# A decoder block on eight cores: two stage barriers removed, one chunk of sparse attention in another order, a shorter setup

## The chip, the cores and the metric

One Trainium2 chip, all eight of its cores, one batch element on each, no traffic between them. Cores 0 to 3 and 4 to 7 are its two dies. A core has TensorE (matmuls, PE in the profile), VectorE (DVE), ScalarE (ACT), GpSimd (POOL) and SyncE (SP), which here only issues DMAs. Each engine works off its own instruction list in order and waits on semaphores. The metric is the device time of the slowest core, in microseconds.

## The reference

Per batch element, with S = 4096 tokens of width 1024:

```
u    = rms_norm(x, g_attn);  (dq, dk, dv, nq, k/v x 3 branches, gates) = split(u @ w_in)
mixer A: 4 heads of differential attention, q and k with rope, causal:
         o = softmax(q0 k0') v - lam * softmax(q1 k1') v,
         lam = exp(l0 . l1) - exp(l2 . l3) + 0.2,  y_a = rms_norm(o) * 0.8
mixer B: 8 heads in 2 groups, gated sum of three branches:
         compressed keys (255 blocks of 32, by an MLP),
         the top 16 of 64 blocks by the compressed probabilities,
         a window of 512
h    = x + (sig(mg0) * (y_a @ w_a) + sig(mg1) * (y_b @ w_b)) @ w_out
y    = rms_norm(h + swiglu(rms_norm(h, g_ffn)), g_fin)
```

rope takes sines and cosines of position times 32 frequencies.

## The kernel before

`build_program` lays five stages one behind the other on each core. A stage hands each engine its list; between stages stands `close` (L1779 to L1781): every engine drains, raises `stage_done` and waits until all five have. The stages share one arena of on-chip memory, in which tiles of a later stage lie over tiles of an earlier one.

- **Setup** (`setup_stage`, L112). SyncE loads two tiles of x, positions, frequencies, lambda's vectors and two gains, two more tiles of x, then an identity and two gains that are used only much later (L152 to L154). GpSimd issues the weights of heads 0 and 1. VectorE waits for all five constants (`const_ld`) and makes the angles of the sine and the cosine tables: one product, then ten operations on 128x1024 for each table (L176 to L200). It hands lambda to ScalarE (Exp, L211), TensorE (a spread over partitions, L222) and back (L206). ScalarE makes the tables by `tables`, L216, at slot 3 of the next stage.
- **Differential stage** (`diff_stage`, L314). A list of slots says what each engine does when. The first 35 slots take the 32 token tiles of 128 through norm (ScalarE L545, GpSimd L365 and L367, VectorE L616), transposes (L461), head 0's projection (L492) and rope. Four buffers of x turn round: the load of x(t+4) waits for VectorE's use of x(t). Each four tiles are also stored to `xTn_s`. Behind come the attention steps, exponentials on ScalarE (L538), with the projections of heads 1 to 3 woven in. The last result is transposed by L476, copied and stored to `yaT_s`.
- **Sparse projection** (`nsa_proj_stage`): 32 tiles, 24 matmuls each (L735), rope on VectorE (L626 to L633), evacuations on ScalarE. Then **compression** of the keys.
- **Sparse attention** (`nsa_att_stage`). Queries come in 8 chunks C of 512 tokens. For each chunk and each of 4 head pairs j there are three chains: CMP (compressed), WIN (window), SEL (selected). `nsa_order` writes them into one list of 744 steps. At step k TensorE makes the scores of step k (L1221) and the products with the values of step k-3 (L1253, L1257); ScalarE makes one exponential per step (L1282). A chain gathers in one of two pairs of banks (pair 0 and 1) and is evacuated by VectorE behind its last step (L1295 to L1315); GpSimd adds it up (L1167, L1176). The chain that next uses the pair waits for that. `topk` picks blocks when the four CMP chains of a chunk are done, `selT` transposes the selection, GpSimd copies it beside the queries (L1151) and `qcopy` (L1143) copies the queries. `ybT` transposes a chunk's results (L1274); VectorE copies them (L1332), SyncE stores them. SEL of chunk C runs beside CMP and WIN of chunk C+1. For C = 1 this order is made by `weave`, which deals the chains of both sides out by shares.
- **Tail** (`tail_stage`). Eight groups of 512 tokens: 16 units of 8 gate matmuls (L1544) and 4 branch matmuls (L1548), in three pairs of banks, a unit q waiting for VectorE's product of unit q-3 (L1647, behind ScalarE's sigmoid L1611); then the output projection (L1564), the residual added (L1661), h stored (L1501) and normalised. Three buffers hold x: x(t+3) is loaded (L1472) when h(t) is stored. GpSimd loads W_out and W_down at the tail's start (L1450, L1452). Then the feed-forward part (L1579, L1593).

## Time and profile before

| | |
|---|---|
| timed runs | 3157.05 and 3124.19 us, median 3140.62 |
| profiled execution | 3160.01 us, span of the slowest core (core 3) 3158.5 us |
| spans of all cores | 3110.9 to 3158.5 us, mean granted clock 0.986 (cores 0, 1, 6, 7) and 0.973 to 0.976 (cores 2 to 5) |
| busy, core 3 | TensorE 2933.9 us (93%), ScalarE 1682.3 (53%), VectorE 1191.4 (38%), GpSimd 383.2 (12%) |
| chain of waits by engine | TensorE 68%, ScalarE 20%, DMA 4%, VectorE 4%, issue 3% |
| clock line of the page, 40 slices of 79 us | `PEclk9899999999888999999999999999899999999999` |
| idle at a barrier | SP L1781: TensorE's first gate matmul 4.6 us, projection 2.4 us |

How to read it: a line such as L1544 is one of the program. The chain of waits is followed back from the last instruction to whatever released each step; work that is not on it costs nothing. The granted clock is TensorE's share of its full speed. Of a profile's timeline rows the number in brackets is the idle time before the row and who ended it. In rows of windows stand the stretch, its length, busy us (and instructions) of TensorE, its weight loads, VectorE, ScalarE and GpSimd, then TensorE's granted clock, the DMA engines' share and GB/s.

### The profile page before, as it was taken

The numbers are of one execution on the slowest core, as the hardware profiler recorded it, in microseconds if no ns is written. First come the engines' busy times: TensorE is split into PE (matmuls) and PEld (weight loads), VectorE is DVE, ScalarE is ACT, GpSimd is POOL, SyncE is SP. The second block draws the span as 40 slices with busy tenths as digits, with TensorE's granted clock in tenths as the row PEclk, the third lists the DMA queues.
The fourth block names the chain that finished last, engine by engine and source line by source line (L and its number), as shares of the span: only waits on it lengthen the run. The fifth ranks groups of instructions, "written<-read, shape, count | busy, mean of one in ns | idle before, by whom it ended". The sixth has DMA issues, their size and how long they took to land.

```text
span 3158.5 us, 65286 instructions; the slowest of 8 cores (3110.9 to 3158.5 us)
## 1 busy us (share of the span) xinstructions
PE 2933.9 (93%) x24510; PEld 1610.4 (51%) x24510; DVE 1191.4 (38%) x3098; ACT 1682.3 (53%) x2410; POOL 383.2 (12%) x533
## 2 busy tenths in 40 slices
PE   4699999999999899999999899999799999999999
PEld 2466565656456556555555444444344444444444
DVE  7754646452674443321200444444122222222222
ACT  5688787889333899999999233332211111111111
POOL 3321212110100332221110100000000000000000
PEclk9899999999888999999999999999899999999999
DMA  8875544201911500000020843434533543543531
GB/s 202 220 110 82 97 81 81 60 10 34 98 43 32 86 13 14 13 13 2 8 62 2 160 140 114 145 128 131 181 127 137 178 142 112 187 140 108 189 132 60
DMA packets 165774, 305.94 MB, mean 97 GB/s; under 512 B 84961, under 2 KB 104802, under 8 KB 157154
## 3 DMA queue, kind: packets, MB, share of 16 engines
q1 hardware_dynamic: 74450, 262.60, 25.2%
q0 software_dynamic: 91024, 39.16, 12.7%
q8 instruction: 210, 3.44, 0.4%
q14 instruction: 90, 0.74, 0.1%
HBM read 282.17 MB, written 70.25 MB: 112 GB/s over the span
## 4 chain that ended last, share of the span: by engine, by line
PE 68%; ACT 20%; DMA 4%; DVE 4%; issue 3%; SPq 1%; POOLq 0%; POOL 0%; DVEq 0%; ACTq 0%
PE banks L1579 17%; ACT arena L1282 16%; PE banks L1593 10%; PE banks L1544 7%; PE banks L512 7%; PE banks L735 5%; PE banks L492 4%; PE banks L451 4%; PE banks L1548 3%; PE banks L1564 3%; ACT arena L538 3%; PE banks L1221 3%; DMA arena<-wgu_s 2%; DMA arena<-x 1%; PE banks L1257 1%
## 5 line engine op out<-in xcount | busy, mean ns | idle before, releaser
L1282 ACT ACTIVATE arena<-banks 128x1024 bf16<-128x1024 f32 (+1 forms) x744 | 685.4, 1017 | 32.8 <-PE banks L1229 12.5
L1579 PE MATMUL banks<-arena 128*128 128x512 bf16 x2816 | 614.6, 381 | 24.7 <-DMA arena<-wgu_s 24.7
L538 ACT ACTIVATE arena<-banks 128x1024 bf16<-128x1024 f32 (+1 forms) x544 | 523.1, 1014 | 101.7 <-PE banks L451 99.5
L1579 PEld LDWEIGHTS banks<-arena 128*128 128x128 bf16 x2816 | 276.0, 98 | 360.4 <-issue 32.7
L1221 PE MATMUL banks<-arena 128*128 128x512 bf16 (+5 forms) x1632 | 369.7, 344 | 58.8 <-ACT arena L1282 27.6
L1623 ACT ACTIVATE arena<-banks 128x512 f32<-128x512 f32 x176 | 104.7, 596 | 494.8 <-PE banks L1579 494.8
L512 PE MATMUL banks<-arena 128*128 128x129 bf16 x4224 | 325.8, 221 | 9.5 <-DVE arena L583 9.3
L512 PEld LDWEIGHTS banks<-arena 128*128 128x128 bf16 x4224 | 266.7, 98 | 82.8 <-issue 48.1
L1593 PE MATMUL banks<-arena 128*128 128x512 bf16 x1408 | 305.2, 379 | 0.0
L1671 DVE TENSOR_TENSOR arena<-arena,banks 128x512 bf16<-128x512 f32 x176 | 121.0, 688 | 485.8 <-PE banks L1579 483.7
L1257 PEld LDWEIGHTS banks<-arena 128*128 128x128 bf16 x5424 | 246.6, 97 | 111.6 <-issue 12.4
L1257 PE MATMUL banks<-arena 128*128 128x65 bf16 x5424 | 279.2, 193 | 0.6
L1544 PE MATMUL banks<-arena 128*128 128x512 bf16 x1024 | 243.5, 381 | 5.0 <-SPq L1781 4.6
L492 PE MATMUL banks<-arena 128*128 128x384 bf16 x1024 | 226.3, 335 | 0.4
L1593 PEld LDWEIGHTS banks<-arena 128*128 128x128 bf16 x1408 | 137.7, 98 | 166.2
L451 PE MATMUL banks<-arena 64*128 64x256 bf16 (+1 forms) x2176 | 211.8, 273 | 8.1 <-ACT arena L538 7.5
L1632 ACT ACTIVATE arena<-arena 128x1024 bf16<-128x1024 f32 x32 | 33.8, 1057 | 291.7 <-DVE arena L1686 291.7
L1611 ACT ACTIVATE arena<-banks 128x512 f32<-128x512 f32 x128 | 76.1, 596 | 196.7 <-PE banks L1544 196.7
L735 PE MATMUL banks<-arena 128*128 128x512 bf16 (+1 forms) x768 | 174.1, 393 | 2.4 <-SPq L1781 2.4
L1647 DVE TENSOR_TENSOR arena<-arena,banks 128x512 f32<-128x512 f32 x128 | 87.9, 688 | 195.5 <-PE banks L1548 180.3
L1544 PEld LDWEIGHTS banks<-arena 128*128 128x128 bf16 x1024 | 99.2, 98 | 120.4 <-issue 7.4
L1221 PEld LDWEIGHTS banks<-arena 128*128 128x128 bf16 (+1 forms) x1632 | 92.4, 95 | 115.7 <-issue 105.2
(174 smaller groups left out, 2888.5 us busy)
## 6 DMA issues: line engine op xcount, KB each, us to landing
arena<-wgu_s SPq DMA_DIRECT2D x176, 512.0 KB, 3.4
arena<-xTn_s SPq DMA_DIRECT2D x40, 1024.0 KB, 6.6
arena<-x SPq DMA_DIRECT2D x64, 512.0 KB, 5.2
h_s<-arena SPq DMA_DIRECT2D x32, 512.0 KB, 5.2
arena<-h_s SPq DMA_DIRECT2D x32, 512.0 KB, 7.4
y<-arena SPq DMA_DIRECT2D x32, 512.0 KB, 2.7
xTn_s<-arena SPq DMA_DIRECT2D x8, 1024.0 KB, 10.1
hT_s<-arena SPq DMA_DIRECT2D x8, 1024.0 KB, 4.0
```

The source lines that it names most:

```text
L451: ins = h.matmul(bk(b0 + st)[:, kk * 256:kk * 256 + w], kT[64 * st:64 * st + 64, 1, kt * 128:(kt + 1) * 128], kT[64 * st:64 * st + 64, 0, ...
L492: ins = h.matmul(bk(PJ[T])[:, 0:384], xg[n % 3][:, k, (t % 4) * 128:(t % 4 + 1) * 128], W[hd % 2][:, k, :], start=k == 0, stop=k == 7, ski ...
L512: ins = h.matmul(bk(4 + st)[:, qs * 129:qs * 129 + 129], P[i % 5][:, st, off:off + 128], dv[hd % 2][:, 2 * p + kk, 0:129], start=p == 0 an ...
L538: h.activation(out=P[i % 5][:, :, 0:w], in_=bk2(i % 2)[:, :, 0:w], func=AF.Exp, scale=0.125)._wait_ge(qk_pe, 2 * (i + 1)).then_inc(ex_a, 1)
L735: ins = h.matmul(bk(3 * b + bi)[:, 0:cn], xg[g % 2][:, k, (t % 4) * 128:(t % 4 + 1) * 128], Wn[:, k, c0:c0 + cn], start=k == 0, stop=k == ...
L1221: ins = h.matmul(to, K, Q, start=i == 0, stop=mask is None, skip_group_check=True)
L1257: ins = h.matmul(bk(o + g)[:, qs * 65:qs * 65 + 65], lhsT, V[:, kt, g, 0:65], start=not begun, stop=st["last"], skip_group_check=True)
L1282: h.activation(out=P[k % 4][0:m, :, 0:hi], in_=bk2(k % 2)[0:m, :, 0:hi], func=AF.Exp, scale=0.125)._wait_ge(qk_pe, 2 * (k + 1)).then_inc(e ...
L1544: ins = h.matmul(bk(b0), c.Wmg[:, k, i * 1024 + dc * 128:i * 1024 + (dc + 1) * 128], xg[gb][:, k, :], start=k == 0, stop=k == 7, skip_grou ...
L1579: ins = h.matmul(bk(b0 + i), wr[J % 6][:, i, k, :], hT[G % 2][:, k, :], start=k == 0, stop=k == 7, skip_group_check=True)
L1593: ins = h.matmul(bk(6 + n2), actT[:, j, qs * 128:(qs + 1) * 128], c.Wd[:, j, n2 * 512:(n2 + 1) * 512], start=j == 0, stop=j == 21, skip_gr ...
L1671: h.tensor_tensor(out=actT[:, j, :], in0=sgl[J % 3], in1=bk(2 * (J % 3) + 1), op=ALU.mult).then_inc(act_v, 1)
```

## The change

It does five things.

1. The two barriers behind the differential stage and behind sparse attention are gone. In their place single engines wait: VectorE and GpSimd wait at the start of the sparse projection until the results of the differential stage are stored, TensorE waits in its second projected tile for the last evacuation. In the tail GpSimd's weight loads wait until sparse attention's results are stored and VectorE's first sum waits until they are added.
2. Sparse attention's last transposes (`ybT` of chunk 7) move on TensorE behind the second unit of the tail.
3. The order of chunk 1's SEL beside chunk 2's CMP and WIN is written out; `weave` is gone. `topk` starts one step earlier for all chunks, and the copy of chunk 2's queries moves from chunk 1's SEL to chunk 1's CMP and WIN (slot 58 to slot 22).
4. The cosine's angle is derived from the sine's by three operations; the angle tables take 13 large operations instead of 21. Positions and frequencies are loaded first and waited for alone.
5. Lambda's steps are spread over slots 3 to 12 of the differential stage; three late constants are loaded from slot 52 there.

```diff
     def sync(h):
-        for t in range(2):
-            diff_x_load(c, h, t)
-        h.dma_start(out=pos_i, in_=c.pos_d).then_inc(const_ld, 16)
-        h.dma_start(out=invf_b, in_=c.invf_d.partition_broadcast(128)).then_inc(const_ld, 16)
+        h.dma_start(out=pos_i, in_=c.pos_d).then_inc(pos_ld, 16)
+        h.dma_start(out=invf_b, in_=c.invf_d.partition_broadcast(128)).then_inc(pos_ld, 16)
+        diff_x_load(c, h, 0)
+        h.dma_start(out=c.gattn_b, in_=c.attn_g_d.partition_broadcast(128)).then_inc(c.gattn_ld, 16)
+        diff_x_load(c, h, 1)
...
+    def late_loads(h):
...
+        h.wait_ge(pos_ld, 32)
+        h.tensor_copy(out=pos_f, in_=pos_i)
...
+        h.scalar_tensor_tensor(out=ta, in0=ta, scalar=-two_pi, in1=ang, op0=ALU.mult, op1=ALU.add)
...
+        h.drain().then_inc(ang_v, 1)
+        h.tensor_scalar(out=tmpi, in0=ta, scalar1=-1.0, scalar2=None, op0=ALU.mult)
+        h.drain()
+        h.tensor_tensor(out=tb, in0=ta, in1=tmpi, op=ALU.max)
+        h.drain()
+        h.tensor_scalar(out=tb, in0=tb, scalar1=-1.0, scalar2=math.pi / 2, op0=ALU.mult, op1=ALU.add).then_inc(ang_v, 1)
+        h.wait_ge(const_ld, 32)
...
+    def tables(h):
...
+        h.wait_ge(lam_v, 1)
+        h.activation(out=lam_s[:, 2:4], in_=lam_s[:, 0:2], func=AF.Exp).then_inc(lam_a, 1)
...
         for k, s in enumerate(slots):
+            if k == NT + 20:
+                c.late_loads(h)
...
     def gpsimd(h):
+        c.wait_diff_stored(h)
         compress_loads(c, h)
...
+                    if t == 1 and bi == 1:
+                        c.wait_diff_read_out(h)
...
     def vector(h):
+        c.wait_diff_stored(h)
         h.memset(c.vs_aug[:, :, :, 64:65], 1.0)
...
-    com, win = four(2, CMP), four(2, WIN)
-    weave(four(1, SEL), com[:2] + [transposes("ybT", 0)] + com[2:] + win[:3] + [transposes("selT", 2)] + win[3:])
+    com, win, sel = four(2, CMP), four(2, WIN), four(1, SEL)
+    for f, _ in enumerate(items(sel[0], 0), 1):
+        if f == 2:
+            alone(transposes("ybT", 0), 1)
+        if f == 4:
+            alone(com[0], 1)
+    nest(win[0], 1, com[1], 3)
+    nest(sel[1], 0, com[2], 3)
+    nest(win[1], 1, com[3], 3)
+    alone(sel[2], 0)
+    alone(win[2], 1)
+    nest(sel[3], 0, transposes("selT", 2), 4)
+    alone(win[3], 1)
...
-            slots[end[(C, CMP, 3)] + 6 + (3 if C > 3 else 2) * m]["topk"] = (C, m)
-        slots[phase[C - 1] + 6]["qcopy"] = C
+            slots[end[(C, CMP, 3)] + 5 + (3 if C > 3 else 2) * m]["topk"] = (C, m)
+        slots[phase[C - 1 if C > 2 else 0] + 6]["qcopy"] = C
...
     def gpsimd(h):
+        c.wait_results_stored(h)
...
+                    if q == 2:
+                        c.last_transposes(h)
...
+                c.wait_last_read_out(h)
...
+                if n == 0:
+                    c.wait_results_added(h)
...
         def tensor_prog(h):
-            p0.tensor(h)
             p2.tensor(h)
+            p3a.tensor(h)
             close(h, 1)
-            p3a.tensor(h)
+            p3b.tensor(h)
             close(h, 2)
-            p3b.tensor(h)
-            close(h, 3)
             p3c.tensor(h)
-            close(h, 4)
             p4.tensor(h)
```

VectorE in the setup, before (the 12 rows from its first wait on: gain, lambda, positions, then the sine's angles):

```order
L169 TENSOR_SCALAR g<-g 128x128
L170 SCALAR_TENSOR_TENSOR arena<-arena 1x64
L172 CAST arena<-arena 128x32
L174 SCALAR_TENSOR_TENSOR arena<-arena 1x64
L176 TENSOR_TENSOR arena<-arena 128x1024
L182 TENSOR_SCALAR arena<-arena 128x1024
L184 CAST arena<-arena 128x1024
L186 CAST arena<-arena 128x1024
L188 TENSOR_SCALAR arena<-arena 128x1024
L190 TENSOR_TENSOR arena<-arena 128x1024
L192 TENSOR_SCALAR arena<-arena 128x1024
L194 TENSOR_TENSOR arena<-arena 128x1024
```

VectorE in the setup now, from its first wait on:

```order
L174 CAST arena<-arena 128x32
L176 TENSOR_TENSOR arena<-arena 128x1024
L182 TENSOR_SCALAR arena<-arena 128x1024
L184 CAST arena<-arena 128x1024
L186 CAST arena<-arena 128x1024
L188 SCALAR_TENSOR_TENSOR arena<-arena 128x1024
L190 TENSOR_SCALAR arena<-arena 128x1024
L192 TENSOR_TENSOR arena<-arena 128x1024
L194 TENSOR_SCALAR arena<-arena 128x1024
L196 TENSOR_TENSOR arena<-arena 128x1024
L198 TENSOR_SCALAR arena<-arena 128x1024
L200 TENSOR_SCALAR arena<-arena 128x1024
```

The positions stand first; one operation (L188) does what two did; no second pass of ten follows, and the gain and lambda come behind.

VectorE in chunk 2 before, around the copy of chunk 0's results (L1332); L1295 to L1315 with a 128x2x4x64 output is the evacuation of a CMP chain, L1300 to L1315 that of another, banks2 and banks3 are the pairs 0 and 1:

```order
L1306 TENSOR_TENSOR arena<-banks3,arena 128x512
L1315 TENSOR_TENSOR arena<-banks3,arena 128x2x4x64
L1295 TENSOR_SCALAR arena<-banks3 128x8
L1296 RECIPROCAL arena<-arena 128x8
L1302 TENSOR_TENSOR arena<-arena 128x8
L1306 TENSOR_TENSOR arena<-banks3,arena 128x512
L1315 TENSOR_TENSOR arena<-banks3,arena 128x2x4x64
L1300 RECIPROCAL arena<-banks2 128x8
L1302 TENSOR_TENSOR arena<-arena 128x8
L1315 TENSOR_TENSOR arena<-banks2,arena 128x512
L1332 COPY arena<-banks3 128x2x4x128 x2
L1295 TENSOR_SCALAR arena<-banks3 128x8
```

The same place now, with L1384 for the copy:

```order
L1352 RECIPROCAL arena<-banks3 128x8
L1354 TENSOR_TENSOR arena<-arena 128x8
L1367 TENSOR_TENSOR arena<-banks3,arena 128x512
L1384 COPY arena<-banks3 128x2x4x128 x2
L1347 TENSOR_SCALAR arena<-banks3 128x8
L1348 RECIPROCAL arena<-arena 128x8
L1354 TENSOR_TENSOR arena<-arena 128x8
L1358 TENSOR_TENSOR arena<-banks3,arena 128x512
L1367 TENSOR_TENSOR arena<-banks3,arena 128x2x4x64
L1352 RECIPROCAL arena<-banks2 128x8
L1354 TENSOR_TENSOR arena<-arena 128x8
L1367 TENSOR_TENSOR arena<-banks2,arena 128x512
```

Before, two CMP chains on pair 1, a SEL chain, the copy and a third CMP chain follow each other; now the copy stands ahead of all four CMP chains, and a WIN or SEL chain stands between any two of them.

TensorE at the end of sparse attention before (L1257 products with values, L1274 the last transposes, L1544 and L1548 the tail's units):

```order
L1257 MATMUL banks<-arena 128x65 [waits sex_a]
L1257 MATMUL banks<-arena 128x65 x3
L1274 MATMUL banks<-ident_bf,arena 128x128 [waits sadd_p,sev_v]
L1274 MATMUL banks<-ident_bf,arena 128x128 x15
L1544 MATMUL banks<-arena 128x512 [waits stage_done,mw_ld,mg_ld0]
L1544 MATMUL banks<-arena 128x512 x7
L1548 MATMUL banks<-arena 128x512 x4
L1544 MATMUL banks<-arena 128x512 x8
L1548 MATMUL banks<-arena 128x512 x4
```

The same place now (L1316, L1229, L1599 and L1603 in the same roles):

```order
L1316 MATMUL banks<-arena 128x65 [waits sex_a]
L1316 MATMUL banks<-arena 128x65 x3
L1599 MATMUL banks<-arena 128x512 [waits mw_ld,mg_ld0]
L1599 MATMUL banks<-arena 128x512 x7
L1603 MATMUL banks<-arena 128x512 x4
L1599 MATMUL banks<-arena 128x512 x8
L1603 MATMUL banks<-arena 128x512 x4
L1229 MATMUL banks<-ident_bf,arena 128x128 [waits sadd_p,sev_v]
L1229 MATMUL banks<-ident_bf,arena 128x128 x15
L1599 MATMUL banks<-arena 128x512 x8
L1603 MATMUL banks<-arena 128x512 x4
```

The transposes and their wait for the last sum moved behind two units of the tail, and `stage_done` is no longer waited for.

## Rows read from the trace of the kernel before

**Rows 1.** Windows, core 3, sparse projection: length, five engines busy, clock, DMA share, GB/s.

```profile
804.00:988.00 184.00, 183.94 (x1005) 98.05 (x1006) 132.20 (x442) 60.74 (x274) 13.36 (x15) 0.82 0.63 65
```

**Rows 2.** The same view, core 0.

```profile
797.00:953.00 156.00, 154.56 (x986) 88.33 (x1003) 130.69 (x441) 60.70 (x274) 13.36 (x15) 0.99 0.80 77
```

**Rows 3.** Timeline of SyncE, setup; start us, us.

```profile
1.98 0.42 SPq L145 DMA_DIRECT2D arena<-pos  x1
```

**Rows 4.** Timeline of VectorE, setup.

```profile
14.83 0.23 DVE L169 TENSOR_SCALAR g<-g 128x128 f32<-128x128 f32 x1 [13.44 <-DMA g<-diff_subln_g]
...
16.79 0.69 DVE L182 TENSOR_SCALAR arena<-arena 128x1024 f32<-128x1024 f32 x1
...
19.86 1.23 DVE L190 TENSOR_TENSOR arena<-arena 128x1024 f32<-128x1024 f32 x1
...
36.86 1.28 DVE L616 SCALAR_TENSOR_TENSOR arena<-arena 128x1024 bf16<-128x1024 f32 x1
```

**Rows 5.** Line L289, the 32 loads of x in the differential stage.

```profile
DMA to landing us min/median/max: 3.8/6.5/14.2
```

**Rows 6.** Line L284, the six weight loads issued from 2.3 to 7.2 us.

```profile
DMA to landing us min/median/max: 17.4/23.2/25.8
```

**Rows 7.** Windows of core 3, setup and the stage behind it.

```profile
30.00:35.00 5.00, 0.00 (x0) 0.00 (x0) 4.62 (x6) 0.00 (x0) 0.00 (x0) 1.00 0.35 34
35.00:40.00 5.00, 2.07 (x16) 1.81 (x17) 3.79 (x9) 1.66 (x2) 0.00 (x0) 1.00 0.10 33
70.00:80.00 10.00, 7.76 (x63) 4.64 (x61) 9.06 (x20) 8.31 (x18) 2.79 (x7) 0.95 1.01 284
```

**Rows 8.** Timeline of ScalarE, ahead of the first exponential.

```profile
137.97 1.28 ACT L538 ACT_TABLE_LOAD   x1
```

**Rows 9.** Timeline of TensorE, end of differential attention.

```profile
801.34 0.34 PE L476 MATMUL banks<-ident_bf,arena 128*128 128x128 bf16 x2 [4.58 <-DVE arena L591]
804.05 11.32 PE L735 MATMUL banks<-arena 128*128 128x512 bf16 x48 [2.37 <-SPq L1781]
```

**Rows 10.** Waits of ScalarE, 1072 to 1130 us; total us, times, longest.

```profile
ACT arena L1282 <- PE banks L1229: 5.6, 4, 3.6
ACT arena L1282 <- PE banks L1221: 2.2, 1, 2.2
ACT arena L1282 <- PE banks L1234: 1.5, 4, 0.4
```

**Rows 11.** The same, 1130 to 1196 us.

```profile
ACT arena L1282 <- PE banks L1234: 1.8, 6, 0.4
ACT arena L1282 <- PE banks L1221: 1.1, 1, 1.1
ACT arena L1282 <- PE banks L1229: 1.0, 4, 0.4
```

**Rows 12.** Line L1302, small operations of VectorE; ns min/median/max.

```profile
L1302 DVE TENSOR_TENSOR arena<-arena x96: 171/173/1219, 1024.3 to 1737.8; 128x8 f32<-128x8 f32 x96
```

**Rows 13.** Chain of waits, end of sparse attention and group 0; start us, us.

```profile
1737.14 0.30 PE banks L1257 x4
...
1746.96 3.53 PE banks L1544 x8
...
1753.95 1.73 PE banks L1544 x8
...
1794.99 8.09 DMA h_s<-arena
...
1803.14 5.35 DMA arena<-x
```

**Rows 14.** Chain of waits, 16 transposes at full clock.

```profile
1140.94 0.89 PE banks L1274 x16
```

**Rows 15.** Line L1472, three loads of x issued from 1746.7 us.

```profile
DMA to landing us min/median/max: 6.2/7.1/10.1
```

**Rows 16.** Timeline of TensorE, first gate matmuls of group 1.

```profile
1812.66 1.89 PE L1544 MATMUL banks<-arena 128*128 128x512 bf16 x8 [0.41 <-DVE arena L1647]
```

More of the change, by code:

```diff
@@ L171, in vector @@
                                accum_out=lam_s[:, 0:1])
-        h.tensor_copy(out=pos_f, in_=pos_i)
         h.drain()
@@ L204, in vector, with lam_spread, lam_copy @@
         h.tensor_scalar(out=lam_s[:, 0:1], in0=lam_s[:, 0:1], scalar1=-0.2, scalar2=None, op0=ALU.add).then_inc(lam_v, 1)
+    def lam_spread(h):
+        h.wait_ge(lam_v, 2)
+        h.matmul(c.bk(0)[:, 0:1], ones_row, lam_s[:, 0:1], start=True, stop=True, skip_group_check=True).then_inc(lam_p, 1)
+    def lam_copy(h):
         h.wait_ge(lam_p, 1)
@@ L435, in tensor @@
         h.wait_ge(c.ident_ld, 16)
-        for s in slots:
+        for n, s in enumerate(slots):
+            if n == 8:
+                c.lam_spread(h)
             if "qk" in s:
@@ L964, in nest @@
                 alone(inner, 1 - pair)
-    def weave(front, back):
-        seqs = [[(x, n) for x in seq for n in range(len(x["parts"]))] for seq in (front, back)]
-        done, run = [0, 0], [None, None]
-        while done[0] < len(seqs[0]) or done[1] < len(seqs[1]):
-            left = [s for s in range(2) if done[s] < len(seqs[s])]
-            left.sort(key=lambda s: (done[s] + s) / len(seqs[s]))
-            late = [max(0, free[s] - len(steps)) if seqs[s][done[s]][1] == 0 else 0 for s in left]
-            s = left[late.index(min(late))]
-            x, n = seqs[s][done[s]]
-            if n == 0:
-                run[s] = items(x, s)
-            next(run[s])
-            done[s] += 1
-            if n == len(x["parts"]) - 1:
-                for _ in run[s]:
-                    pass
     for j in range(4):
@@ L1176, in gpsimd, with wait_banks, result_transposes, last_transposes @@
                     h.tensor_tensor(out=dst, in0=tmp[n % 2], in1=heads_of(acc[C % 2], j), op=ALU.add).then_inc(add_p, 1)
[L1178 to L1189 removed]
+    def wait_banks(h, previous):
+        if previous is None:
+            return
+        kind, x = previous
+        if kind == "chain":
+            h.wait_ge(ev_v, chains[x]["ev1"])
+        elif kind == "selT":
+            h.wait_ge(selt_v, x - 1)
+        else:
+            h.wait_ge(ybt_v, 2 * (x + 1))
+    def result_transposes(h, s):
+        C = s["ybT"]
+        h.wait_ge(add_p, adds[C])
+        wait_banks(h, s["ybT_previous"])
+        for qs in range(4):
+            for fc in range(4):
+                ins = h.transpose(bkb(s["ybT_bank"] + qs // 2)[:, (qs % 2) * 512 + fc * 128:(qs % 2) * 512 + (fc + 1) * 128],
+                                  yb_bf[:, qs, fc * 128:(fc + 1) * 128], c.ident_bf[:])
+        ins.then_inc(ybt_pe, 1)
+    def last_transposes(h):
+        result_transposes(h, next(s for s in slots if s.get("ybT") == NG - 1))
+    def wait_last_read_out(h):
+        h.wait_ge(ybt_v, 2 * NG)
+    def wait_results_added(h):
+        h.wait_ge(add_p, adds[NG - 1])
+    def wait_results_stored(h):
+        h.wait_ge(yb_st, 16 * NG)
+    c.last_transposes, c.wait_last_read_out = last_transposes, wait_last_read_out
+    c.wait_results_added, c.wait_results_stored = wait_results_added, wait_results_stored
+    def tensor(h):
         for s in slots:
```

152 lines of the change are left out of this document (64 added, 88 removed).

## The prediction

> **What bounds the kernel now.** I read the spans of the cores first. The slowest core of the profiled execution is core 3, with the 3158.5 us of the table above; the execution took 3160.0 us, so 1.5 us lie around the span. The two timed runs are 3124.2 and 3157.1 us, so the profiled one stands 19.4 us above their median of 3140.6. The stretches say where that spread comes from: the sparse projection takes core 3 184 us at a granted clock of 0.82 and core 0 156 us at 0.99 for the same matmuls [rows 1, 2]. That 28 us is nearly the whole distance between the two timed runs. The sums below are made against 3160.0, and the result is then laid on the median.
>
> Then the chain of waits, stage by stage. It runs through TensorE in the projections and the tail and through ScalarE's exponentials in sparse attention. The change touches four places where neither of the two works: the setup, the two stage ends, and one chunk of sparse attention.
>
> **1. Setup.** VectorE starts at 14.83 us, when the last of five constants lands, though it needs positions and frequencies only, which were issued from 1.98 us on, behind two loads of x [rows 3, 4]. Then 21 large operations run to about 35.3 us, and the first normalised tile is begun at 36.86 [rows 4]. The same rows give the pitch: an operation with one input starts 0.77 us before the next (0.69 busy), one with two inputs takes 1.23 and 0.07 more. The change keeps 13: eight at 0.77, five at 1.30, 12.7 us, where 21 took 19.9. That is 7.2 us. The start: the quickest of the 32 loads of x landed after 3.8 us, the slowest after 14.2 [rows 5], and the positions now go out first, at about 1.1 us. I take a start at 6 us, with the last large operation done at about 19 us, and 0.8 us for the small ones behind it. The round trip of lambda through ScalarE and TensorE no longer stands ahead of the first tile. So the first tile comes at about 19.8 us, 17.1 us earlier.
>
> What is late next? Two things. The first projection of a tile needs head 0's weights, issued at 2.3 to 4.1 us; the six weight loads take 17.4 to 25.8 us to land [rows 6], so it cannot start before some 24 to 27 us. It stood at about 41.8 us, so 14 us remain there. And x(4) and its followers are issued once tiles 0 to 3 are consumed: at about 20 us instead of 38.2, when the weight loads still fill the DMA engines. The engines' share was 0.35 and 0.10 in the 8 us ahead of 38.2, some 6 us of idle engines [rows 7]; the change fills them. It also takes the three late constants, 1.06 MB, out of this stretch, some 4 us at the 284 GB/s that the same view shows at 70 us. Together 10 us, and since the stage behind runs at a DMA share of 1.01 [rows 7] I take that 10 as what reaches its end. Ends: x(4) lands only 3.8 us behind the last weights' 33.0 (7.2 + 25.8), at 36.8 instead of 42.0 (38.2 + 3.8): 5.2 us. Nothing collides: 17.1 us. The 10 is nearest to the row of idle shares.
>
> The late constants now go out at slot 52, about 155 us. SyncE's queue there has group loads that were asked for two groups ahead; I cost it at nothing, and if the cover failed it would be three issues of 1.5 to 2 us.
>
> ScalarE loads the exponential's table at 137.97 us, 1.28 us on the chain ahead of the first exponential [rows 8]. Now lambda's exponential stands behind the sines, so the table is there already: 1.3 us gained (ends 0 and 1.3). The Trainium skill, page "ScalarE: Activation LUTs", section "What ACT_TABLE_LOAD costs", counts 2.66 us for a switch, with a drain behind the load. By that the gain would be 1.4 us larger and the result 3111; the row shows the activation directly behind the load, so the row's figure stands.
>
> **2. End of differential attention.** TensorE makes the last transposes at 801.34 for 0.34 us, and begins the projection at 804.05 [rows 9]. Its last transposes still wait for VectorE, so the 4.6 us ahead of them stay; only 804.05 − 801.68 = 2.3 us go. VectorE and GpSimd now wait by themselves for the stored results, at 803.7, and VectorE's first work is due when a bank of eight matmuls is full, over 3 us behind the start: hidden.
>
> **3. Chunk 2 of sparse attention.** ScalarE is the bound here. Before its exponentials of this stretch it waited 5.6 + 2.2 + 1.5 = 9.3 us in 52 steps, 52 to 103 [rows 10]; in the 67 steps of the next chunk 1.8 + 1.0 = 2.8, without the 1.1 of its start [rows 11]. The cause is in VectorE's order: three compressed chains, one selected chain and the copy of chunk 0's results follow each other, all but one on the same pair of banks. The new order has one compressed chain at a time, and the copy early. I leave 2.8 us of waits: 6.5 gained. The transposed selection is now made 6 steps ahead of its use instead of 7. At 5 steps the next chunk waits 1.1 us [rows 11], so 6 cost at most some 0.2. Net 6.3. Ends: 7.1 (only 52/67 of the 2.8 remain) and 4.3.
>
> The lower end comes from GpSimd. A 128x8 operation of VectorE, 0.17 us as a rule, took up to 1.22 [rows 12], as where GpSimd copies queries for 1.9 us. The two copies move from chunk 2 into chunk 1; if each delays an evacuation there by 1.22 − 0.17 = 1.05 us and nothing covers it, 2 us go. I cost them at nothing, since a chain's banks have three steps of slack there. The Trainium skill, page "SBUF — State Buffer", section "SBUF: two separate sides", has an exclusive lock on the port pair of VectorE and GpSimd, and the loser waits for the whole instruction. By it the copies only carry their cost to a new place, and the result would be 3115 instead of 3113.
>
> **4. End of sparse attention.** TensorE's last matmul ends at 1737.4. Then 16 transposes wait for the last sum, the results are stored, and the first gate matmuls start at 1746.96 and take 3.53 us for eight instead of 1.73 [rows 13]; the granted clock had fallen to the lower level, 1.2 GHz, in the idle time. The third unit begins at 1753.95. Now two units of 1.73 + 0.86 follow 1737.5 at once, then the transposes (0.89 us at 2.4 GHz [rows 14]): the third unit begins at 1743.6. That is 10.4 us. VectorE's first product waits behind the copy of the transposed results and comes at about 1745.5, and TensorE needs it at 1746.0: just covered.
>
> What is late next is group 0's residual. Its x(3) can be loaded only when h(0) is stored: 8.09 us for the store, 5.35 for the load [rows 13], because W_down is still arriving. GpSimd waits for the stored results before it issues W_out and W_down, so those come no earlier, and the residual comes 10.4 us earlier into the same traffic. The store is issued at 1784.6 and lands at 1792.7; the load takes 5.3, up to the 10.1 of the loads at 1746.7 [rows 15]: 1798.0 to 1802.8. From its landing to TensorE's restart it was 1812.66 − 1808.49 = 4.2 us [rows 13, 16]: restart at 1802.2 to 1807.0, so 5.7 to 10.4 us stay. I take the middle, 8.0.
>
> **Sum.** 10 + 1.3 + 2.3 + 6.3 + 8.0 = 27.9 us. 3160.0 − 27.9 = 3132; on the median, 3140.6 − 27.9 = 3113. The ends of the terms add to 17.5 and 38.2. An execution like the slower one with the low end gives 3142, one like the faster with the high end 3086.
>
> **Rivals.**
> A. The setup pays only what the weight loads leave, 5.2 instead of 10: 3118. For it: the slowest load of x, 14.2 us [rows 5], is one that was issued at 5 us beside them. Against: 6 us of idle engines [rows 7]. Chance 0.2.
> B. The collisions are mild at both places, setup 17.1 and tail 10.4: 3103. Chance 0.12.
> C. The projection of cores 2 to 5 is granted 0.99 in all runs, as on core 0: 28 us less on the slow execution, 14 on the median: 3099. Nothing in the change does that directly. Chance 0.08.
> D. The change does not do what it says at the stage ends, because in-order waits remain: the first already keeps 4.6 of 7 us. If VectorE's copy kept the fourth unit 8 us: 3121. Chance 0.05.
> E. Slower. With the idle 10 us gone ahead of the tail, cores that fell to 0.82 in the projection [rows 1] fall there too. The tail's gate stage is bound by TensorE; by rows 1 and 2, 156 us of such work cost 28 more. So from 156 us on the clock eats the 27.9, and over 200 us it costs 36: 3149. Against: the clock line of the page (table above) stands at 9 through the tail but for one slice. Chance 0.04.
>
> The forecast itself has 0.51. The range 3086 to 3142 takes in A to D. About 2% is what a measurement of this kernel can tell from no change: faster means under 3078. No case reaches it, not even every upper end on a run like the faster one (3086); 0.04 is left for what I do not see. Slower means over 3203: 0.01. Within: 0.95.
>
> **What will show it.** First tile at about 20 us, first projection at 24 to 28, first exponential 11 to 13 us earlier than 139.3. No table load there. The sparse projection directly behind the last transposes. ScalarE's waits in steps 52 to 104 at about 3 us. Third gate unit 6 us behind the end of attention; a wait of 0 to 5 us in front of the gate matmuls of group 1. It is wrong if x(4) lands after 37 us, if the copies of queries hold up chunk 1, or if the clock of another stage differs from the rows.

## The result and the profile after

The kernel after is faster, but by less than forecast. Over 43 timed runs its median is 3139.53 us, the kernel before's over 42 runs 3156.64; the ratio of comparable runs is 0.9942, 95% interval 0.9913 to 0.9971. The forecast for the change was 27.9 us, 0.9%; 0.58% of 3140 is 18 us. The medians count some runs of up to 3534 us, in which one die or both were granted less clock and which the ratio leaves out, and the other times of both kernels lie mostly on two levels about 28 us apart (after: 3105 to 3119 and 3133 to 3147), the same spread as in [rows 1, 2]. Where a profile shows it, that spread is TensorE's granted clock on a pair of cores in one stage. So I compare cores of equal clock: all pairs (0 and 1, 2 and 3, ...) whose two cores were granted 0.984 or more, the slower core of each, median.

Each row of the table is one chip; "before" was timed on each of them. The other names are the experiments below.

| chip | before | others |
|---|---|---|
| A | 3124.6 | copies late 3102.7, counts 3101.8, W_down late 3102.5, counts and W_down late 3098.1 |
| B | 3121.6 | **after 3104.6**, old order 3103.7, constants early 3103.7, barrier back 3108.3 |
| C | 3122.3 | **after 3104.3**, copies and W_down late **3092.1**, setup only 3109.9 |

By it after is 17.0 and 18.0 us below before. (15 to 60 pairs in each entry. After was not timed on chip A beside the experiments there; they are set against it by the distance to before.)

The profiled execution of after took 3106.15 us. From its page and its view of the cores:

```profile
span 3104.2 us, 65259 instructions; the slowest of 8 cores (3093.1 to 3104.2 us)
...
PE 2897.9 (93%) x24510; PEld 1599.1 (52%) x24510; DVE 1183.7 (38%) x3090; ACT 1680.8 (54%) x2409; POOL 386.2 (12%) x533
...
PEclk9999999999999999999999999999899999999999
...
PE 67%; ACT 18%; DVE 7%; issue 4%; DMA 3%; POOLq 0%; DVEq 0%; POOL 0%; SPq 0%; ACTq 0%
```
```profile
core 2: 3104.2 us, clock 0.986
core 3: 3096.0 us, clock 0.986
```

"issue" has grown from 3% to 4% of the chain, and below it turns out to be one place. The table gives each stage's length as the mean over the cores (for the projection of before, the four undisturbed ones), read from the starts of the exponentials (one a step in sparse attention) and of the gate matmuls. "Middle of group 1" is gate matmul 192.

| stretch, us | before | after | setup only | copies and W_down late |
|---|---|---|---|---|
| start to first exponential | 136.3 | 122.6 | 123.7 | 124.1 |
| differential stage, first to last exponential | 655.8 | 656.3 | 656.1 | 656.3 |
| from there to sparse attention | 194.8 | 192.7 | 196.2 | 192.8 |
| steps 0 to 40 | 41.6 | 41.4 | 40.8 | 41.9 |
| **steps 40 to 52** | 11.6 | **19.4** | 11.6 | 11.6 |
| steps 52 to 104 | 57.4 | 51.4 | 57.2 | 51.3 |
| steps 104 to 743 | 606.4 | 606.3 | 606.3 | 606.2 |
| last exponential to first gate matmul | 10.7 | 1.0 | 10.7 | 1.0 |
| to the start of group 1 | 57.6 | 56.8 | 57.9 | 56.8 |
| **to the middle of group 1** | 21.7 | **27.9** | 21.7 | 21.7 |
| feed-forward part | 936.7 | 934.5 | 935.5 | 935.5 |

Two stretches are longer in after, by 7.8 and 6.2 us.

**The setup.** Timeline of VectorE, start and length in us, idle time before in brackets:

```profile
6.49 0.18 DVE L174 CAST arena<-arena 128x32 f32<-128x32 int32 x1 [5.11 <-DMA arena<-invf]
6.75 1.23 DVE L176 TENSOR_TENSOR arena<-arena 128x1024 f32<-128x1024 f32 x1
...
18.68 0.69 DVE L204 TENSOR_SCALAR arena<-arena 128x1024 f32<-128x1024 f32 x1
...
19.99 1.29 DVE L651 SCALAR_TENSOR_TENSOR arena<-arena 128x1024 bf16<-128x1024 f32 x1
...
25.81 1.28 DVE L651 SCALAR_TENSOR_TENSOR arena<-arena 128x1024 bf16<-128x1024 f32 x1 [1.98 <-POOL arena L392]
```

The tables start at 6.5 instead of 14.8 us and end at 19.4; the first tile comes at 20.0 instead of 36.9 [rows 4]. The fifth tile (mean of the cores) comes at 32.0 instead of 43.9 us, 11.9 us earlier: the loads of x(4) to x(6), asked for at 21.4 to 23.9 us, took 8.9 to 9.8 us. So the 17 us of the first tile have become 12 there already.

**The end of the differential stage**, timeline of TensorE: no idle time is left between the transposes (L505) and the projection (L773), where 2.37 us stood [rows 9].

```profile
784.62 0.37 PE L505 MATMUL banks<-ident_bf,arena 128*128 128x128 bf16 x2 [4.58 <-DVE arena L626]
784.85 10.29 PE L773 MATMUL banks<-arena 128*128 128x512 bf16 x48
```

**Steps 40 to 52.** The chain of waits of core 2:

```profile
991.98 0.70 DVE arena L1367
992.85 1.29 POOLq L1175
994.14 19.66 issue
1013.80 1.89 POOLq L1175
1015.85 1.90 POOLq L1177
1017.98 1.27 POOL arena L1209
1019.34 0.70 DVE arena L1367
1020.46 0.60 PE banks L1316 x8
```

L1175 is the drain that GpSimd makes ahead of each copy of queries (L1176). Its line, and the last of GpSimd's six transfers of the gate weights (L1430, issued at 973.8):

```profile
L1175 POOLq DRAIN  x4: 1356/1822/20866, 992.8 to 1090.8; - x4
```
```profile
L1430 POOL DMA_DIRECT2D arena<-w_branch_b x1: 795/795/795, 973.8 to 973.8; - x1
...
DMA to landing us min/median/max: 39.6/39.6/39.6
```

One drain, begun at 992.8, took 20.87 us and ended at 1013.7. The last weights landed at 973.8 + 39.6 = 1013.4. On each of the eight cores the drain ended 0.2 to 0.3 us behind that landing, at 1008.4 to 1016.7 us. Behind it in GpSimd's order stood the two copies and the sums (L1209) that free VectorE's buffers, so VectorE, TensorE and ScalarE ran dry one after the other. Waits of 1000 to 1030 us, total, times, longest:

```profile
POOL arena L1176 <- issue: 19.8, 2, 19.7
ACT arena L1334 <- PE banks L1293: 13.0, 7, 10.2
DVE arena L1367 <- POOL arena L1209: 12.3, 1, 12.3
...
PE banks L1316 <- DVE arena L1352: 9.6, 1, 9.6
```

Every core of after has one drain of 16.1 to 20.9 us there; in before, where the copies come 36 steps later, no drain of the stage is over 2.5 us.

**Group 1 of the tail.** Chain of core 2, then TensorE on core 0:

```profile
1740.08 9.07 DMA h_s<-arena
1749.22 8.42 DMA arena<-x
...
1761.81 3.57 PE banks L1599 x8
1765.38 1.71 PE banks L1603 x4
```
```profile
1750.41 1.03 PE L1603 MATMUL banks<-arena 128*128 128x512 bf16 x4
1755.27 3.57 PE L1599 MATMUL banks<-arena 128*128 128x512 bf16 x8 [3.83 <-DVE arena L1703]
1758.64 1.87 PE L1603 MATMUL banks<-arena 128*128 128x512 bf16 x4
1760.34 1.89 PE L1599 MATMUL banks<-arena 128*128 128x512 bf16 x8
```

The store of h(0) and the load of x(3) take 17.5 us, where before had 13.4 [rows 13] and core 0 of before 12.4. TensorE stops for 3.8 to 4.5 us. Its next eight gate and four branch matmuls take 3.57 and 1.7 us on the chain instead of 1.73 and 0.86: after the stop it runs at the lower level, 1.2 GHz (granted clock 0.50 on core 0 from 1755 to 1760 us), so another 2.7 us go.

### The profile page after: what moved, and what is told of

Its sections match the earlier page's. It is cut to its first block, busy times and chain, and to the rows that moved or that the text cites. A ratio compares the mean times of both kernels' runs of the same rounds, so it can differ in the third digit from the quotient of the medians.

```text
span 3104.2 us, 65259 instructions; the slowest of 8 cores (3093.1 to 3104.2 us)
## 1 busy us (share of the span) xinstructions
PE 2897.9 (93%) x24510; PEld 1599.1 (52%) x24510; DVE 1183.7 (38%) x3090; ACT 1680.8 (54%) x2409; POOL 386.2 (12%) x533
## 3 DMA queue, kind: packets, MB, share of 16 engines
q1 hardware_dynamic: 74450, 262.60, 24.9%
q0 software_dynamic: 91024, 39.16, 12.9%
## 4 chain that ended last, share of the span: by engine, by line
PE 67%; ACT 18%; DVE 7%; issue 4%; DMA 3%; POOLq 0%; DVEq 0%; POOL 0%; SPq 0%; ACTq 0%
PE banks L1635 20%; ACT arena L1334 15%; PE banks L1649 10%; PE banks L1599 7%; PE banks L541 7%; PE banks L521 5%; PE banks L480 4%; PE banks L1603 4%; PE banks L1620 3%; PE banks L1280 3%; ACT arena L567 2%; DMA arena<-x 2%; PE banks L1316 1%; DVE arena L664 1%; DVE arena L661 1%
## 5 line engine op out<-in xcount | busy, mean ns | idle before, releaser
L1316 PEld LDWEIGHTS banks<-arena 128*128 128x128 bf16 x5424 | 246.2, 97 | 120.2 <-issue 20.0
L1316 PE MATMUL banks<-arena 128*128 128x65 bf16 x5424 | 279.0, 193 | 10.5 <-DVE arena L1352 9.6
L1599 PE MATMUL banks<-arena 128*128 128x512 bf16 x1024 | 243.7, 381 | 4.5 <-DVE arena L1703 4.5
L1599 PEld LDWEIGHTS banks<-arena 128*128 128x128 bf16 x1024 | 99.3, 98 | 119.9 <-issue 7.4
L773 PE MATMUL banks<-arena 128*128 128x512 bf16 (+1 forms) x768 | 147.4, 349 | 0.0
```

The costliest lines, as they stand in the source:

```text
L773: ins = h.matmul(bk(3 * b + bi)[:, 0:cn], xg[g % 2][:, k, (t % 4) * 128:(t % 4 + 1) * 128], Wn[:, k, c0:c0 + cn], start=k == 0, stop=k == ...
L1316: ins = h.matmul(bk(o + g)[:, qs * 65:qs * 65 + 65], lhsT, V[:, kt, g, 0:65], start=not begun, stop=st["last"], skip_group_check=True)
L1599: ins = h.matmul(bk(b0), c.Wmg[:, k, i * 1024 + dc * 128:i * 1024 + (dc + 1) * 128], xg[gb][:, k, :], start=k == 0, stop=k == 7, skip_grou ...
```

## The experiments

Each kernel was timed in five rounds beside before on the same chip; weights behind the copies was profiled once and not timed further. Most of the effects are smaller than the spread of whole runs: by these the ratio to before is 0.9938 with the copies late and 0.9945 with W_down late, which does not differ from after's 0.9938 to 0.9947. What is said below of them rests on the lengths of the stages and on the pairs.

Theories. (1) GpSimd's drain lasts until its own transfers have landed; that, and nothing in the copies, costs steps 40 to 52. (2) W_down's traffic holds the residual and gives back most of what the barrier's removal wins. (3) The order of chunk 2 is worth the 6 us. Rivals: the copies hold up VectorE wherever they stand; the stop in the tail belongs to the order of work; the gain at steps 62 to 66 comes from elsewhere.

**Copies late**.

```diff
-        slots[phase[C - 1 if C > 2 else 0] + 6]["qcopy"] = C
+        slots[phase[C - 1] + 6]["qcopy"] = C
```

> The kernel after, with the two copies of chunk 2's queries back at step 58 (they stood at step 22); the new order of chunk 2 stays. On core 0 the kernel after was ahead of the kernel before by 13.8 us at step 40 of sparse attention, by 8.0 at step 52 and by 13.6 at step 104: some 6 us are lost at steps 41 to 42 (up to 10 on core 2) and won again at 62 to 66. Theory 1: GpSimd's drain ahead of the copies (it took 16.1 us on core 0, 20.9 on core 2) lasts until the gate weights that GpSimd issued have landed, and all of GpSimd's sums queue behind it. At step 58 they have landed, so the drain is short: the lead is 13.8 at step 52 and 19 to 20 at step 104, and the time is 5 to 7 us below the kernel after. Theory 2: the copies themselves (1.9 us each) hold up VectorE or the banks wherever they stand: the loss moves from steps 41 to 42 to steps 58 to 66 and the time stays within 2 us of the kernel after. Theory 3: the loss at step 42 belongs to the stage's start (the transfers of the gate weights) and not to the copies: it stays where it is.

Measured: steps 40 to 52 took 11.6 us, steps 52 to 104 51.4. The pairs' time is 21.9 us below before, where after on the other two chips was 17.0 and 18.0. That is 4 to 5 us, where the stage gave back 7.8 to 8.7 and I expected 5 to 7; without after on this chip the difference can't be placed. The drain, core 4:

```profile
L1175 POOLq DRAIN  x2: 1931/1952/1972, 1029.8 to 1031.9; - x2
```

The loss neither moves with the copies nor stays at the stage's start, as the other two theories had it.

**Counts for drains**. The copies stay at step 22.

```diff
-                    h.drain()
+                    if C == 2:
+                        wait_pos(h, add_p, made[0])
+                        wait_pos(h, rep_p, made[1])
+                    else:
+                        h.drain()
                     h.tensor_copy(out=QS[C % 2][gp, g], in_=nqT[gp, :, C * 512:(C + 1) * 512]).then_inc(rep_p, 1)
+                    made[1] += 1
```

(`made` counts GpSimd's own sums and copies; behind the copies it waits for `rep_p` in the same way.)

> The kernel after, copies of chunk 2's queries still at step 22, but GpSimd waits for its own counts (its last sum, its first copy) instead of draining. Theory 1 (the drain waits for GpSimd's own unfinished transfers, not for its arithmetic): the first copy starts within 1.5 us of the sum ahead of it, at about 995 us instead of 1009 to 1014, with the weights still arriving; the lead stays 13 to 14 us through step 52 and is 19 to 20 at step 104; 5 to 7 us below the kernel after. Theory 2 (something else on GpSimd, the copies or their sources being late): the first copy still starts behind 1008 us, and the loss at step 42 stays. A copy beside the weights may also be slow by itself: then it starts at 995 but takes far more than 1.9 us.

Measured, timeline of GpSimd on core 2, with the weights still arriving:

```profile
995.11 1.27 POOL L1218 TENSOR_TENSOR arena<-arena 128x512 bf16<-128x512 f32 x1 [1.76 <-DVE arena L1377]
996.52 3.90 POOL L1181 COPY arena<-arena 64x2048 bf16<-64x2048 bf16 x2
1001.32 1.26 POOL L1218 TENSOR_TENSOR arena<-arena 128x512 f32<-128x512 f32 x1 [0.90 <-DVE arena L1377]
```

The copy follows 0.14 us behind the sum, both copies take the usual 3.9 us, and steps 40 to 52 take 11.6 us. The pairs' time is 22.8 us below before, 5 to 6 us better than after's distance. Only the kind of wait was changed, so the 7.8 us of the stage are the drain's.

**Weights behind the copies.** GpSimd issues the six transfers directly behind the copies at step 22; the drains stay.

```diff
-        gate_weight_loads(c, h)
...
+                if C == 2:
+                    gate_weight_loads(c, h)
```

> The kernel after with its drains, copies at step 22, but the six transfers of the gate weights issued by GpSimd behind the copies instead of at the stage's start. If the drain waits for GpSimd's own unfinished transfers, there are none now: no drain over 2.5 us at the copies, the first copy within 2 us of the sum ahead of it, steps 40 to 52 in 11.6 us. If the drain waits for anything else in the first 40 steps, it stays 16 to 21 us long. The weights then arrive until about 1050 us and should hold nobody up; the next drains, at chunk 2's selection, come at about 1080 us.

Measured: no long drain, as expected, and steps 40 to 52 in 12.9 us (11.6 expected). But the program lost: steps 52 to 104 took 69.0 us instead of 51.4, 17.6 more, and its four undisturbed pairs stand 7.6 us above after's on the same chip. I had said that the weights hold up nobody. Chain and the mask's load (L936, also GpSimd's) on core 2:

```profile
1023.15 22.74 DMA arena<-cmask
1046.02 0.61 PE banks L1274 x2
```

The mask of chunk 2 was asked for at 1023.1 and landed 22.7 us later, behind the weights that GpSimd had issued before it; in after the same 256 KB took 4.1 us. So these transfers follow each other. Loads of another engine's queue fare differently: x(3), SyncE's, asked for while W_down was arriving, took 8.4 us and landed at 1757.6, 5.3 us ahead of W_down's end at 1762.9 (core 2 of after). The Trainium skill, page "DMA: Bandwidth & Descriptors", section "Queues, rings and completion order", has each DMA engine take turns between the queues that have work, a packet at a time; the 8.4 us agree with that.

**W_down late**.

```diff
-        for kq in range(2):
-            h.dma_start(out=c.Wd[:, 11 * kq:11 * kq + 11, :], in_=...).then_inc(wd_ld, 16)
         for t in range(NT):
             e = t % 8
+            if t == 4:
+                for kq in range(2):
+                    h.dma_start(out=c.Wd[:, 11 * kq:11 * kq + 11, :], in_=...).then_inc(wd_ld, 16)
```

> The kernel after, with the two transfers of W_down issued behind the statistics of tile 3 instead of at the start of the tail (W_out stays). On core 0 x(3) was asked for 7.7 us behind the store of h(0) and took 9.2 us; TensorE then stood still for 3.8 us and its next unit of 12 matmuls took 5.2 us instead of 2.6; in the kernel before it did not stop there and the load took 4.9 us. Theory 1: W_down's traffic makes store and load long. Then the store takes about 3 and the load 3.5 to 4.5 us, TensorE does not stop in front of group 1's fourth unit, and the time is 5.5 to 6.5 us below the kernel after. Rival: the 6 us are set by the order of the work on VectorE or by the store itself; then store plus load stay over 13 us or TensorE stops elsewhere by as much, and the time stays within 2 us. If W_down is then late for the feed-forward part (2152 us) something shows there: not expected, 54 us of transfers against 380 us.

Measured: from the last exponential to the middle of group 1 79.5 us on average (after on chips B and C: 86.1 and 85.9). The pairs' time is 22.1 us below before, 4 to 5 us better than after's distance on the other chips, a little under the 5.5 to 6.5 expected: W_down now arrives under the later gate matmuls, which took 0.8 to 1.8 us longer in the three kernels that have it there (381.3 to 382.3 instead of 380.5 from the middle of group 1 to the feed-forward part). The rival falls: the order on VectorE was not touched.

**Counts and W_down late**.

> Both changes together: GpSimd waits for counts instead of draining around the copies at step 22, and W_down goes out behind tile 3. The two places do not share a wait, so if both theories hold the gains add: 11 to 13 us below the kernel after on every core, about 0.990 of the kernel before by the like-for-like times. If the kernel is held elsewhere (the loss of one place only hides another), less than 8 us.

Measured: ratio to before 0.9913 (95% interval 0.9900 to 0.9926), pairs 26.5 us below before. That is 8.5 to 9.5 us better than after's distance, not 11 to 13. The stages have the whole gain (steps 40 to 52 in 11.6 us, 79.5 us at the end of attention); 0.5 us went in steps 52 to 104 (51.9), 1.4 us in the gate part. By these terms it should be 12 to 13 us; the rest, 3 to 5 us, I can't place: after did not run on this chip.

**After again, on two chips**.

> The kernel after, nothing changed, as the measure for the three runs beside it on this chip, since the differential stage of the first four experiments ended some 2 to 3 us later than in the profiled run of after, and by the chip. Expected: 17 to 21 us below the kernel before by undisturbed pairs of cores, the loss of 5 to 10 us at steps 41 to 42 on every core, and the stop of TensorE of 3 to 5 us in front of group 1's fourth unit.

> The kernel after once more, as the measure for the runs beside it on this chip. By the two earlier times: 17 to 20 us below the kernel before by undisturbed pairs of cores, with 86 us from the last exponential of sparse attention to the middle of group 1.

Measured: 17.0 and 18.0 us below before by pairs; steps 40 to 52 in 17.1 to 23.6 us over the sixteen cores; 86.1 and 85.9 us to the middle of group 1.

**The old order**. The `weave` of before for chunk 2, its copies at step 58, `topk` 6 behind.

```diff
-    com, win, sel = four(2, CMP), four(2, WIN), four(1, SEL)
...
+    com, win = four(2, CMP), four(2, WIN)
+    weave(four(1, SEL), com[:2] + [transposes("ybT", 0)] + com[2:] + win[:3] + [transposes("selT", 2)] + win[3:])
```

> The kernel after, with chunk 2 of sparse attention in the order of the kernel before (two chains at a time over all of it, copy of chunk 0's results later), the copies of its queries back at step 58 and its selection 6 steps behind the compressed chains as before. Beside the run with only the copies late this gives the price of the order alone. If the forecast of 6.3 us for the order holds, steps 52 to 104 take 57 us as in the kernel before (57.2 there, 51.3 with the new order and late copies), with ScalarE waiting some 9 us in them, and steps 0 to 52 take 53.5 as before; the time is then that of the kernel after within 1 us on every core whose drain took 16 us, since the new order's 6 us and the drain's 6 us cancel. Rival: the 6 us at steps 62 to 66 come from something else than the order (the earlier copies, an emptier queue): then steps 52 to 104 stay near 51.5 us and the time is 5 us below the kernel after.

Measured: steps 52 to 104 took 57.8 us, with the new order and late copies 51.4. Waits of ScalarE in those steps, first with the old order (core 3), then with the new and late copies (core 4):

```profile
ACT arena L1341 <- PE banks L1295: 5.4, 4, 3.4
ACT arena L1341 <- PE banks L1287: 2.8, 1, 2.8
ACT arena L1341 <- PE banks L1300: 1.3, 4, 0.4
```
```profile
ACT arena L1334 <- PE banks L1293: 2.5, 5, 0.9
ACT arena L1334 <- PE banks L1288: 0.5, 2, 0.3
```

The order is worth 6.4 us, all of it waits. And the old order's time, 3103.7, is that of after, 3104.6: in after the order's gain and the drain's loss cancel.

**Constants early**: the three late constants (1.06 MB) back in the setup, behind the loads of x.

> The kernel after, with the three late constants (1.06 MB) back in the setup, behind the four loads of x, instead of at slot 52 of the differential stage. I had reckoned them as some 4 us of the 10 that the setup pays. If so, the first exponential of the differential stage comes 3 to 4 us later than in the kernel after on the same chip (about 124 us instead of 121), the first tile within 0.5 us of where it was. Rival: the head's weights and the loads of x are not bound by the traffic of the constants: first exponential within 1 us, and no change of the time that can be seen.

Measured: first exponential at 125.3 us on average (118.3 to 128.5), after on the same chip 123.8 (121.9 to 125.7). The 1.5 us are less than the cores differ; the time moved by 0.9 us the other way. My 4 us for them are not shown, nor that they are worth anything.

**Barrier back**: a barrier behind sparse attention, the last transposes ahead of it.

```diff
+            c.last_transposes(h)
+            close(h, 3)
             p4.tensor(h)
```

> The kernel after, with the barrier behind sparse attention back and the last 16 transposes made ahead of it. I had forecast 10.4 us for the third gate unit and 5.7 to 10.4, taken as 8.0, at the end. By the trace of after the first gives 10.0 and all but some 4 goes again in group 1, since x(3) then waits longer for W_down's transfers. If so: the third gate unit 10 us later than in the kernel after, TensorE without a stop of over 1 us in front of group 1's fourth unit, and the time 3 to 4.5 us above the kernel after. By my forecast it would be 8 us above. If the stop in group 1 stands with the barrier too, it has nothing to do with the barrier's going, and the time is 10 us above.

Measured: first gate matmul 10.4 us behind the last exponential instead of 1.0, the middle of group 1 89.8 instead of 86.1: 3.7 us, and 3.7 us in the time (3108.3 against 3104.6). TensorE does not stop:

```profile
1770.19 1.03 PE L1601 MATMUL banks<-arena 128*128 128x512 bf16 x4
1771.06 1.89 PE L1597 MATMUL banks<-arena 128*128 128x512 bf16 x8
```

So the removal wins 9.4 us at the barrier and 0.9 in group 0 and loses 6.5 of them in group 1 (28.3 instead of 21.8).

**Setup only**: both barriers, chunk 2 and the last transposes as in before.

> The new setup alone (positions first, fewer table operations, late constants, lambda's exponential behind the sines); both barriers, the order of chunk 2 and the last transposes as in the kernel before. By my terms 10 + 1.3 = 11.3 us; the first exponential of the differential stage comes 11 to 14 us earlier than in the kernel before (mean over the cores 136.3 there), and the time is 10 to 13 us below the kernel before, in other words 5 to 8 us above the kernel after. If the whole of after's gain is the setup's and the three other parts cancel each other, it stands within 2 us of the kernel after.

Measured: ratio 0.9967 (0.9954 to 0.998), pairs 12.4 us below before and 5.6 above after.

**Copies and W_down late**: the two repairs by place.

> The kernel after with the copies of chunk 2's queries at step 58 and W_down behind tile 3: the two repairs, the first by place instead of by counts. Steps 40 to 52 of sparse attention 11.6 us (after: 16 to 24), steps 52 to 104 51.4 us, and 79.3 us from the last exponential to the middle of group 1 (after: 86). Together 6 to 10 and 6.8 us, so 11 to 13 us from the end of the differential stage to the end of the program; the time some 6 to 11 us below the kernel after on this chip, less than the sum if the two cores of a pair hold each other up in the feed-forward part, as the runs with one repair suggest. Rival: only 1 to 3 us remain in the time, since the feed-forward part takes back what comes before it.

Measured: ratio 0.9905 (0.9890 to 0.9920), pairs at 3092.1, 12.2 us below after on the same chip, a little over the 6 to 11 expected, and 30.2 below before. This beats both kernels. Store and load of the residual on core 0:

```profile
L1555 SPq DMA_DIRECT2D h_s<-arena x1: 327/327/327, 1730.4 to 1730.4; - x1
...
DMA to landing us min/median/max: 2.6/2.6/2.6
```
```profile
L1526 SPq DMA_DIRECT2D arena<-x x1: 328/328/328, 1735.1 to 1735.1; - x1
...
DMA to landing us min/median/max: 4.3/4.3/4.3
```

2.6 + 4.3 us instead of 7.7 + 9.2, and TensorE goes through. The rival, that the feed-forward part takes the gain back, falls.

## Why the prediction was right or wrong

The measured gain is 17 to 18 us, the forecast was 27.9. Two steps lost 10 to 12 us between them, and the last step, what counts as no change, was wrong as well.

**Setup and table load: right in size.** Forecast 10 + 1.3 = 11.3 us; alone it gave 12.4 us in time, and the first exponential came 12.6 us earlier than in before (136.3 to 123.7). Start 6.5 us (forecast 6), first tile 20.0 (19.8), first projection 24.9 (24 to 27). No table is loaded ahead of the first exponential. What is behind the 10 is less sure: of its two reasons the constants' 4 us are not shown, and the idle DMA engines were not tested by themselves. What the trace shows is that x(4) sets the pace there: it lands at about 31 us, not at 36.8 as for the lower end, and ScalarE waits 4.9 us for it (core 2). Rival A (5.2 us) and B's full 17.1 both fall.

**End of differential attention: right, as far as shown.** Forecast 2.3 us; the stretch from the last exponential to sparse attention is 2.1 us shorter than in before, and TensorE's wait is gone. No run takes this barrier alone: setup only, which has it, spends 196.2 us there, 3.5 more than after and 1.4 more than before.

**Chunk 2, the order: right.** Forecast 6.3 us net; 6.0 in the traces of before and after, 6.4 alone. ScalarE's waits in the stretch fell from 9.3 us to 3.0 (with the copies late), I had left 2.8.

**Chunk 2, the copies: wrong.** The step was "The two copies move from chunk 2 into chunk 1 ... I cost them at nothing", with 2 us at worst. They cost 7.8 us in the profiled run (8.3 and 8.7 in the two others), more than the order wins. I had weighed the copies' 1.9 us against VectorE's small operations, and left out the drain ahead of each. A drain needs a price at its new place, and at its new place GpSimd's 6 MB of weights were still arriving; my windows had no row of steps 22 to 40. The prediction named "if the copies of queries hold up chunk 1" as what would make it wrong, and they did, for another reason than the one I had priced. The price that I had weighed is there and small. With counts (core 2) GpSimd's copies end at 1000.42, and one of VectorE's 0.17 us operations takes until then:

```profile
999.91 0.54 DVE L1364 TENSOR_TENSOR arena<-arena 128x8 f32<-128x8 f32 x1
```

Nothing of it reaches the stage: steps 22 to 40 took 18.9 us with early copies and counts, 19.2 with late ones. The 0.5 us that early copies with counts do cost (51.9 against 51.4 in steps 52 to 104) lie at step 103, 75 us behind the copies, where TensorE waits for GpSimd's copy of chunk 2's selection. The Trainium skill, page "SBUF — State Buffer", section "SBUF: two separate sides", has the loser of the port pair wait for the whole instruction; the 0.54 us agree with that.

**End of sparse attention: right in mechanism, too large.** Forecast 8.0, from 5.7 to 10.4; measured 3.7 (the barrier put back) to 4.3 (the stages of before and after), below the lower end. The first part is as worked out: the third gate unit begins 6.0 us behind attention's last matmul where it stood 16.4 behind (core 3), 10.4 us earlier, and the residual is what is late next. The collision was mis-sized in two terms. The load of x(3) took 8.4 and 9.2 us, near the 10.1 of [rows 15], while I took the middle. And I stopped the sum at TensorE's restart: the stop itself put it to 1.2 GHz for twelve matmuls, 2.7 us. Without them 6.4 to 7.0 us would have stayed, inside the range. [rows 13] had that very price, 3.53 us for eight gate matmuls, at the place where the idle time went; I did not carry it to the place where the idle time would come. With W_down late both go, and the end of attention pays 90.0 − 79.5 = 10.5 us, the 10.4 of the upper end.

**What counts as no change: wrong.** I wrote that about 2% is what a measurement of this kernel can tell. With the runs that were made the interval is ±0.3%, and 0.9942 lies outside it. My own sum, 0.9%, would have told me that the result hinges on it: "faster" deserved most of the chance, not 0.04. The spread of the two shown runs is not the uncertainty of a ratio, once its cause, a stage's clock on some cores, is known and compared apart.

**The other rivals.** C fell: both levels of time remain. D fell: the third unit stands where the sum has it. E fell: all cores of the profiled run have a mean clock of 0.984 or more. In the tail the lower level stands for 3.4 to 6.8 us in group 1 on seven of the eight cores, and for 17 to 21 us early in the feed-forward part, as in before.

The terms as measured, 12.4 + 2.1 + 6.0 − 7.8 + 4.3 = 17.0 us, lie at the 17.0 and 18.0 of the pairs. They come from different chips and partly from stages, partly from whole times, so that they meet this closely is in part luck.

## What to carry to other kernels

A move of one operation moves the waits written around it: list every instruction of the moved step, drains too, and ask for each what is under way at the new place, transfers of its own engine above all. A wait for the engine's own count does the same ordering work without waiting for transfers. Where a barrier goes, look one dependency on, at the short load that will now meet the large prefetch, and price the restart at the lower clock; a large transfer that nobody needs for 380 us can wait behind it.

## What the runs showed of the hardware

- A drain of GpSimd ended 0.2 to 0.3 us behind the landing of its own last transfer on all eight cores (16.1 to 20.9 us long, copies waiting), while with counts the same copies ran at their usual 1.9 us beside the same transfers. With the weights not yet issued (weights behind the copies) the drain was short.
- GpSimd's 256 KB load took 22.7 us behind its own 6 MB instead of 4.1.
- The two cores of a pair end the program 7.3 to 9.8 us apart in the profiled runs of before and after, while they enter the feed-forward part 0.7 to 6.7 us apart: the one behind takes 934.6 to 943.0 us for it, the other 932.2 to 934.5. That they share something there is a guess; no run here tested it.
- In the profiled run of W_down late, cores 4 and 5 took some 25 us more for the differential stage at a mean clock of 0.969, their projection being as on the others; cores 6 and 7 took some 25 us more for the feed-forward part, with a stretch of 150 to 161 us at a granted clock of 0.81. So the lower level is not tied to the projection.
